# Two starting places for streamed weight tiles: a block that moves its weights through the array finds them 32 bytes further than a block that loads them

## The chip, the cores and the metric

The kernel runs on one core of a Trainium2 chip. The metric is device time in microseconds (us), here the median of three runs. Instructions on TensorE (PE) come in pairs: a weight load puts a 128x128 tile into the array (the loaded, or stationary, operand), and a matmul then sends the other operand through it (the moving operand), 256 or 512 columns in this kernel. On-chip memory (SBUF) has 128 partitions; an address in this text is a byte offset within each partition, the same in all 128.

## The reference

One transformer-like stack on 256 tokens of width 2048, all in float32: a first block (a gated delta rule and an RWKV-7 recurrence side by side, cross-attention to 256 memory tokens, a squared-ReLU MLP) and a second one (dilated and neighbourhood attention). Nearly all the arithmetic is products with large weight matrices:

```python
y = xn @ w_in[l]                                   # 2048 x 7472, then the two recurrences ("mixers")
h = h + mixed @ w_out[l]
h = h + _cross_attention(hn, mn, wq, wk, wv, wo)   # four 2048 x 2048 matrices
h = h + jnp.square(jax.nn.relu(hn @ mlp_w_up[l])) @ mlp_w_down[l]   # 2048 x 8192 and back
...
h = jnp.einsum('bsd,de->bse', x, w_in[layer])      # second block, 2048 x 8192
out = jnp.einsum('bse,ed->bsd', y, w_out[layer])
```

## The kernel before, in words

**Blocks and halves.** Every weight matrix is cut into blocks of 2048 rows by 512 columns (`block_table`, line 123; a few are smaller); 91 blocks run one after the other. A block is streamed in halves of two 128-row tiles. Its weights arrive by DMA, two halves at a time, in one of four slots `weights_raw` (`sync_stream`, line 631). Float32 is kept by splitting every operand in two numbers: ScalarE copies a half into one of four `weights_head` tiles in a rounded 32-bit format (`scalar_split`, line 664), VectorE writes what is left, raw minus head, into `weights_rest` (`vector_split`, line 675), which lies over the same bytes as `weights_raw`. Activations are split in the same way, into a head and a rest tile. TensorE makes three products for each pair of tiles (head by head, head by rest, rest by head; `tensor_block`, line 687) and adds them up in PSUM.

**Two ways round.** The field `flip` of a block says which operand is loaded. Where it is True (line 713), a 128x128 piece of the weights is loaded and 256 columns of activations move through it: `w_in`, `xattn_wk`, `xattn_wq`, `mlp_w_up` and three quarters of `w_in_2`. Where it is False (line 716), 128x128 pieces of activations are loaded and 512 columns of weights move: `xattn_wv`, `w_out`, `xattn_wo`, `mlp_w_down`, the other quarter of `w_in_2`, and `w_out_2`.

**Which activations.** `operand_of` (line 682) picks the tile: `operand_head`/`operand_rest` for most blocks; `second_operand_*` for `xattn_wq` and `mlp_w_up`; `mlp_hidden_*` for `mlp_w_down`.

**Where the tiles lie.** `Room.take` (line 335) places tiles one behind the other and rounds each start up to a multiple of 32 bytes. The weight tiles come first, at 16512 = 129 x 128, and their sizes are multiples of 128 bytes. Rows inside the big tiles are 512, 1024 or 2048 bytes apart, so every piece that a matmul reads starts at the place of its tile modulo 128.

**Order.** In the first stage and in the attention of the second block, a hand-written table (`ORDER`) weaves the steps of the recurrences or heads between the matmuls of the blocks; in between, blocks run without a break. ScalarE and VectorE split four halves ahead of TensorE (`RING`), and SyncE fetches a slot as soon as TensorE is done with it (the wait on `used`, line 641).

Of the kernel before, what the change touches and what calls it, by code (L numbers as in the profile page):

```python
# [8 lines left out]
F32 = mybir.dt.float32  # L9
F32R = mybir.dt.float32r  # L10
# [5 lines left out]
P = 128  # L16
# [4 lines left out]
SLOT_K = 4  # L21
COLS = 512
HALF_K, SLOTS, RING = 2, 4, 4
# [12 lines left out]
LORA = LORA_W + LORA_A + LORA_G  # L36
# [120 lines left out]
BLOCKS = block_table()  # L157
HALVES = BLOCKS[-1].half + BLOCKS[-1].halves
OF_HALF = [b for b, block in enumerate(BLOCKS) for _ in range(block.halves)]
# [169 lines left out]
class Room:  # L329
# [2 lines left out]
    def __init__(self, nc):  # L332
        self.nc, self.at, self.top = nc, (nc.sbuf_base + 31) // 32 * 32, 0

    def take(self, name, *shape, dt=F32):
        size = math.prod(shape[1:]) * (2 if dt == BF16 else 4)
        tile = self.nc.alloc_sbuf_tensor_at(name, list(shape), dt, offset=self.at)
        self.at = (self.at + size + 31) // 32 * 32
        self.top = max(self.top, self.at)
        return tile  # L340
# [26 lines left out]
class Program:  # L367
# [21 lines left out]
    def tiles(self, room):  # L389
        take = room.take  # L390

        at = room.at
        self.raw = [take(f"weights_raw{j}", P, SLOT_K, COLS) for j in range(SLOTS)]
        room.at = at
        self.rest = [take(f"weights_rest{j}", P, SLOT_K, COLS, dt=F32R) for j in range(SLOTS)]
        self.head = [take(f"weights_head{k}", P, HALF_K, COLS, dt=F32R) for k in range(RING)]
        self.operand = take("operand_head", P, KT, T, dt=F32R), take("operand_rest", P, KT, T, dt=F32R)
        self.cst = take("constants", P, N_CONST)
        self.par = take("parameters", P, 2 * P)
        self.junk = take("junk", P, D, dt=BF16)  # L400
        self.ss, self.rstd = take("square_sums", P, 4), take("rstd", P, 4)
        self.minus_half = take("minus_half", P, 16)
        self.diag = take("diagonals", P, NT, P)
        self.sq_parts, self.norm_scale, self.rstd_wide = take("square_parts", P, NT, 4), take("norm_scales", P, 2, NT), take("rstd_wide", P, T)
        self.a_dt = take("a_log_dt_bias", P, 2, GDN_H)
        base = room.at

        self.lora = take("lora", P, 3, T)
        self.rbuf = take("rwkv_rkv", P, 24, T)
        silu = room.at  # L410
        self.before = [take(f"before_silu{g}", P, 2, T) for g in range(2)]
        self.y_out = [take(f"silu_out{c}", P, T) for c in range(4)]

        room.at = silu
        self.mem_part = [take(f"mem_quarter{k}", P, NT, COLS) for k in range(2)]
        self.filt, self.half_tanh = take("filtered", P, T), take("half_tanh", P, T)
        self.filt_w = take("filter_taps", P, 4, 4)
        mixing = room.at

        self.x_nat = take("x", P, NT, D)  # L420
        self.rows = take("parameter_rows", P, 2, P)
        self.t5, self.dil = take("t5_bias", 32, AH), take("dilated", 32, 4 * T)
        self.t5_tab = take("t5_table", AH, 2 * T)
        self.rpb, self.na_tab = take("rpb", AH, 7, 31), take("na_table", AH, 7, P)
        room.at = mixing
        self.mem_nat = take("mem", P, NT, D)

        room.at = mixing
        self.gdn_tiles(lambda name, *shape: take("gdn_" + name, P, *shape))
        self.rw_tiles(room, lambda name, *shape: take("rw_" + name, P, *shape))  # L430

        room.at = base
        self.h = take("h", P, NT, D)
        later = room.at

        self.second = take("second_operand_head", P, KT, T, dt=F32R), take("second_operand_rest", P, KT, T, dt=F32R)
        behind = room.at
        self.xk, self.xv, self.qh = take("xa_k_T", P, KT, T), take("xa_v", P, NT, D), take("xa_head_q_T", P, XD // P, T)
        self.e, self.e_T = take("xa_weights", P, NT, T), take("xa_weights_T", P, NT, T)
        self.mx, self.den = take("xa_max", P, NT), take("xa_sum", P, NT)  # L440

        room.at = behind
        self.relu = [take(f"mlp_relu{g}", P, 2, T) for g in range(2)]
        self.hid = [take("mlp_hidden_" + x, P, KT, T, dt=F32R) for x in ("head", "rest")]

        self.fin_gain = take("norm_final_rows", P, D)

        room.at = later
        half_w = AH * AD
        self.part = [dict(qk=take(f"att_qk_T_{n}", P, 16, T), v=take(f"att_v_{n}", P, NT, half_w),  # L450
                          g=take(f"att_gate_T_{n}", P, 8, T)) for n in "ab"]
        self.g_tanh = take("att_gate_tanh", P, 2, T)
        stats = [[take(f"att_{name}{k}", P, 2, NT) for name in ("max", "sum")] for k in range(2)]
        wide = lambda x: x.rearrange("p (a i) t -> p a i t", a=2)
        k_a = self.part[0]["qk"][:, 8:16, :]
        ps = self.ps

        self.sets = [(take("att_scores", P, 2, NT, T), take("att_weights_T", P, 2, NT, T), *stats[0],
                      [ps[k] for k in (2, 3, 2, 3, 4)]),
                     (wide(k_a[:, 0:4, :]), wide(k_a[:, 4:8, :]), *stats[1], [ps[k] for k in (5, 6, 5, 6, 7)])]  # L460

        room.at = later
        self.ln_rows, self.normed = take("ln_rows", P, 2, D), take("ln_normed", P, NT, D)
        self.ln_sums, self.ln_mean = take("ln_sums", P, NT, D // COLS), take("ln_mean", P, NT)
        assert room.top <= self.nc.sbuf_usable_end, room.top
# [165 lines left out]
    def sync_stream(self, first, last):  # L631
        sp = self.sp
        for l in range(first, last):
            yield l
            block, slot = BLOCKS[OF_HALF[2 * l]], l % SLOTS
            part = 2 * l - block.half
            first = block.row + part * HALF_K * P
            rows = slice(first, first + SLOT_K * P)
            w = self.w[block.weights]
            if l >= SLOTS:  # L640
                sp.wait_ge(self.used, 2 * (l - SLOTS) + 2)
            if TABLES_FROM <= l < TABLES_FROM + 2 * AH and l % 2 == 0:
                self.sync_table((l - TABLES_FROM) // 2)
            if block.cols == COLS:
                sp.dma_start(self.raw[slot][:, :, :],
                             w[rows, block.col:block.col + COLS].rearrange("(k p) n -> p k n", p=P)) \
                    .then_inc(*self.weights_arrived[slot].inc())
                continue

            sp.dma_start(self.raw[slot][:, :, 0:LORA],  # L650
                         w[rows, LORA_COL:LORA_COL + LORA].rearrange("(k p) n -> p k n", p=P)) \
                .then_inc(*self.weights_arrived[slot].inc())
            sp.dma_start(self.raw[slot][:, :, LORA:3 * P],
                         w[rows, 4 * GDN_W:4 * GDN_W + 96].rearrange("(k p) n -> p k n", p=P)) \
                .then_inc(*self.weights_arrived[slot].inc())

    def half_tiles(self, n):

        cols = BLOCKS[OF_HALF[n]].cols
        rows = slice(n % 2 * HALF_K, (n % 2 + 1) * HALF_K)  # L660
        return (self.raw[n // 2 % SLOTS][:, rows, 0:cols], self.head[n % RING][:, :, 0:cols],
                self.rest[n // 2 % SLOTS][:, rows, 0:cols])

    def scalar_split(self, n):
        if n >= HALVES:
# [1941 lines left out]
```

## Time and profile before

| | |
|---|---|
| median of 3 runs | 2440.38 us (2440.34 to 2445.35) |
| profiled execution, its own time | 2441.47 us |
| its span, first to last instruction | 2440.2 us |
| TensorE matmuls busy | 2364.6 us (97%) |
| VectorE, ScalarE, GpSimd busy | 57%, 44%, 7% |
| mean granted TensorE clock | 0.995 |

Matmuls overlap in the trace: a record lasts some 160 ns longer than the distance to the start of the next one, and its end is modelled. The rate of TensorE is therefore read from starts, not from durations. A line of the timeline is one instruction: its start in us, its duration in us, engine, line, operation, output and inputs (tile numbers are left out), partitions by columns.

### The profile page before, as it was taken

To read this page: it belongs to the slowest core of one execution; us is meant where nothing else is said; L and a number is where in the kernel's file an instruction comes from. 1 tells how busy PE (TensorE), PEld (TensorE's weight loads), DVE (VectorE), ACT (ScalarE), POOL (GpSimd) and SP (SyncE) were. 2 spreads that over 40 slices of the span, in tenths; PEclk is the share of its full clock that TensorE was granted. 3 is DMA by queue.
4 is the path that set the end of the run, shared out by engine and by line. 5 is a ranking of instruction groups with operands and counts; after the bars stand their busy time and mean duration, and the time that the engine had idled before them with its cause. 6 is when DMAs were issued, how large, how long until landed. Compare 5 with 4: busy or idle time off the path is not lost.

```text
span 2440.2 us, 42693 instructions
## 1 busy us (share of the span) xinstructions
PE 2364.6 (97%) x18594; PEld 2112.4 (87%) x18594; DVE 1379.1 (57%) x1988; ACT 1071.8 (44%) x1651; POOL 169.5 (7%) x204
## 2 busy tenths in 40 slices
PE   6999999999999999999999999999999999999995
PEld 6999999979887778988997997997997998989874
DVE  4478685665556545445544444444445555666666
ACT  5444454444444444344443443443444444545542
POOL 0010212221111000000000000000000000000001
PEclk9999999999999999999999999999999999999998
DMA  6545445534443575445655665555564555566553
GB/s 228 175 145 180 134 147 164 157 93 143 132 140 113 162 277 179 143 145 173 207 188 177 189 189 175 188 190 176 187 190 159 185 177 185 177 190 187 168 177 123
DMA packets 233335, 415.75 MB, mean 170 GB/s; under 512 B 28409, under 2 KB 49404, under 8 KB 231868
## 3 DMA queue, kind: packets, MB, share of 16 engines
q1 hardware_dynamic: 213708, 385.39, 49.7%
q10 hardware_dynamic: 19440, 27.64, 3.3%
q8 instruction: 146, 2.39, 0.4%
q14 instruction: 41, 0.34, 0.0%
HBM read 402.41 MB, written 18.44 MB: 172 GB/s over the span
## 4 chain that ended last, share of the span: by engine, by line
PE 89%; DVE 5%; ACT 3%; issue 1%; DMA 1%; SPq 0%; ACTq 0%; POOL 0%; DVEq 0%; POOLq 0%
PE bank L713 47%; PE bank L716 29%; ACT weights_head L673 2%; DVE weights_rest L680 2%; PE bank L1554 1%; PE bank L1564 1%; PE bank L1561 1%; PE bank L1990 1%; PE bank L2006 1%; PE bank L1881 1%; PE bank L1897 1%; PE bank L1265 1%; PE bank L1259 1%; PE bank L1998 1%; PE bank L1537 0%
## 5 line engine op out<-in xcount | busy, mean ns | idle before, releaser
L680 DVE TENSOR_TENSOR weights_rest<-weights_raw,weights_head 128x1024 fp32r<-128x1024 f32 (+1 forms) x696 | 852.0, 1225 | 814.6 <-ACT weights_head L673 803.4
L673 ACT ACTIVATE weights_head<-weights_raw 128x1024 fp32r<-128x1024 f32 (+1 forms) x696 | 735.1, 1057 | 1051.3 <-PE bank L713 567.4
L713 PE MATMUL bank<-operand_head,weights_head 128*128 128x256 f32 x1968 | 584.7, 297 | 5.4 <-DVE weights_rest L680 2.7
L713 PE MATMUL bank<-operand_rest,weights_head 128*128 128x256 f32 x1968 | 556.0, 283 | 0.0
L713 PE MATMUL bank<-operand_head,weights_rest 128*128 128x256 f32 x1968 | 555.8, 282 | 0.0
L713 PEld LDWEIGHTS bank<-operand_head,weights_head 128*128 128x128 f32 x1968 | 375.7, 191 | 27.5 <-issue 11.2
L713 PEld LDWEIGHTS bank<-operand_rest,weights_head 128*128 128x128 f32 x1968 | 376.3, 191 | 0.5
L713 PEld LDWEIGHTS bank<-operand_head,weights_rest 128*128 128x128 f32 x1968 | 375.9, 191 | 0.0
L713 PE MATMUL bank<-second_operand_head,weights_head 128*128 128x256 f32 x1280 | 360.9, 282 | 2.1 <-DVE h L765 1.3
L713 PE MATMUL bank<-second_operand_rest,weights_head 128*128 128x256 f32 x1280 | 358.0, 280 | 0.0
L713 PE MATMUL bank<-second_operand_head,weights_rest 128*128 128x256 f32 x1280 | 356.4, 278 | 0.0
L716 PE MATMUL bank<-weights_head,operand_head 128*128 128x512 f32 x640 | 258.1, 403 | 11.9 <-DVE weights_rest L680 3.8
L716 PE MATMUL bank<-weights_head,operand_rest 128*128 128x512 f32 x640 | 250.4, 391 | 0.0
L716 PE MATMUL bank<-weights_rest,operand_head 128*128 128x512 f32 x640 | 250.1, 391 | 0.0
L713 PEld LDWEIGHTS bank<-second_operand_head,weights_head 128*128 128x128 f32 x1280 | 240.4, 188 | 4.6 <-DVE weights_rest L680 4.2
L713 PEld LDWEIGHTS bank<-second_operand_rest,weights_head 128*128 128x128 f32 x1280 | 240.7, 188 | 0.2
L713 PEld LDWEIGHTS bank<-second_operand_head,weights_rest 128*128 128x128 f32 x1280 | 240.6, 188 | 0.0
L716 PE MATMUL bank<-weights_head,mlp_hidden_head 128*128 128x512 f32 x512 | 203.6, 398 | 5.1 <-DVE h L765 5.1
L716 PE MATMUL bank<-weights_head,mlp_hidden_rest 128*128 128x512 f32 x512 | 202.5, 396 | 0.0
L716 PE MATMUL bank<-weights_rest,mlp_hidden_head 128*128 128x512 f32 x512 | 202.5, 395 | 0.0
L716 PEld LDWEIGHTS bank<-weights_head,operand_head 128*128 128x128 f32 x640 | 120.5, 188 | 45.7 <-DVE weights_rest L680 13.8
L716 PEld LDWEIGHTS bank<-weights_head,operand_rest 128*128 128x128 f32 x640 | 120.4, 188 | 26.1
(388 smaller groups left out, 2362.8 us busy)
## 6 DMA issues: line engine op xcount, KB each, us to landing
weights_raw<-in_w_in_dram SPq DMA_DIRECT2D x120, 1024.0 KB, 5.3
weights_raw<-in_mlp_w_up_dram SPq DMA_DIRECT2D x64, 1024.0 KB, 5.3
weights_raw<-in_mlp_w_down_dram SPq DMA_DIRECT2D x64, 1024.0 KB, 5.1
weights_raw<-in_w_out_dram SPq DMA_DIRECT2D x32, 1024.0 KB, 5.2
weights_raw<-in_xattn_wk_dram SPq DMA_DIRECT2D x16, 1024.0 KB, 6.4
weights_raw<-in_xattn_wv_dram SPq DMA_DIRECT2D x16, 1024.0 KB, 5.6
weights_raw<-in_xattn_wq_dram SPq DMA_DIRECT2D x16, 1024.0 KB, 5.1
weights_raw<-in_xattn_wo_dram SPq DMA_DIRECT2D x16, 1024.0 KB, 5.1
```

What stands on the lines that cost most here:

```text
L673: self.act.activation(head, raw, ACT.Copy).then_inc(self.head_made, 1)
L680: self.dve.tensor_tensor(rest, raw, head.bitcast(F32), ALU.subtract).then_inc(self.rest_made, 1)
L713: m = pe.matmul(bank[:, o:o + T], w[:, k, c * P:(c + 1) * P], x[:, kt, :], **kw)
L716: m = pe.matmul(bank[:, :], x[:, kt, g * P:(g + 1) * P], w[:, k, :], **kw)
L1259: m = pe.matmul(b1[r, i * C:(i + 1) * C], self.level[l % 2][r, i, :], self.xq[r, 0, i, :], start=True, stop=True)
L1265: pe.matmul(b2[r, i * C:(i + 1) * C], self.xq[r, 1, i, :], self.yy[r, i, :], start=True, stop=True)
L1554: m = pe.matmul(bx[r, n * C:(n + 1) * C], self.lvr[l % 2][r, n, :], self.xr[r, n, :], start=True, stop=True)
L1561: pe.matmul(by[r, n * C:(n + 1) * C], self.qr[r, n, :], self.yr[r, n, :], start=True, stop=True)
L1564: m = pe.matmul(by[r, (4 + n) * C:(5 + n) * C], self.yr[r, n, :], self.qr[r, n, :], start=True, stop=True)
L1881: m = pe.matmul(b0[:, i * T:(i + 1) * T], self.qh[:, c, i * P:(i + 1) * P], self.xk[:, n * (XD // P) + c, :], start=c == 0, stop=c == XD / ...
L1897: m = pe.matmul((b2, b3)[c // 2][:, (c % 2) * T:(c % 2 + 1) * T], self.xv[:, k, at:at + P], self.e_T[:, k, :], start=k == 0, stop=k == NT - 1)
L1990: m = pe.matmul(b[a][:, i * T:(i + 1) * T], q[c, i * P:(i + 1) * P], k_[c, :], start=True, stop=True)
```

## The change

`take` gets an optional place modulo 128 (`past`). The twelve weight tiles are each made 32 bytes longer (8 more float32 per partition) and start at a multiple of 128. Each gets two views: for blocks that load their weights (`flip` True) the view begins at the tile's start, for blocks that move them it begins 8 elements, 32 bytes, later. The DMA, both splits and the matmuls of a block use the view of its `flip`. All tiles behind the weights move by 928 bytes, so their places modulo 128 go up by 32.

```diff
-    def take(self, name, *shape, dt=F32):
+    def take(self, name, *shape, dt=F32, past=None):
+
+        if past is not None:
+            self.at = (self.at - past + P - 1) // P * P + past
         size = math.prod(shape[1:]) * (2 if dt == BF16 else 4)
...
         at = room.at
-        self.raw = [take(f"weights_raw{j}", P, SLOT_K, COLS) for j in range(SLOTS)]
+        raw = [take(f"weights_raw{j}", P, SLOT_K * COLS + 8, past=0) for j in range(SLOTS)]
         room.at = at
-        self.rest = [take(f"weights_rest{j}", P, SLOT_K, COLS, dt=F32R) for j in range(SLOTS)]
-        self.head = [take(f"weights_head{k}", P, HALF_K, COLS, dt=F32R) for k in range(RING)]
+        rest = [take(f"weights_rest{j}", P, SLOT_K * COLS + 8, dt=F32R, past=0) for j in range(SLOTS)]
+        head = [take(f"weights_head{k}", P, HALF_K * COLS + 8, dt=F32R, past=0) for k in range(RING)]
+        place = lambda x, flip: x[:, 0 if flip else 8:x.shape[1] - 8 * flip].rearrange("p (k n) -> p k n", n=COLS)
+        self.raw, self.rest, self.head = ({flip: [place(x, flip) for x in tiles] for flip in (True, False)}
+                                          for tiles in (raw, rest, head))
         self.operand = take("operand_head", P, KT, T, dt=F32R), take("operand_rest", P, KT, T, dt=F32R)
...
-                sp.dma_start(self.raw[slot][:, :, :],
+                sp.dma_start(self.raw[block.flip][slot][:, :, :],
                              w[rows, block.col:block.col + COLS].rearrange("(k p) n -> p k n", p=P)) \
...
-        cols = BLOCKS[OF_HALF[n]].cols
+        cols, flip = BLOCKS[OF_HALF[n]].cols, BLOCKS[OF_HALF[n]].flip
         rows = slice(n % 2 * HALF_K, (n % 2 + 1) * HALF_K)
-        return (self.raw[n // 2 % SLOTS][:, rows, 0:cols], self.head[n % RING][:, :, 0:cols],
-                self.rest[n // 2 % SLOTS][:, rows, 0:cols])
+        return (self.raw[flip][n // 2 % SLOTS][:, rows, 0:cols], self.head[flip][n % RING][:, :, 0:cols],
+                self.rest[flip][n // 2 % SLOTS][:, rows, 0:cols])
```

The order of instructions is the same on every engine, and so are their shapes and waits. What is different is where operands start. Worked out from the layout, in bytes modulo 128 (loaded operand, moving operand), with the number of matmuls:

| blocks | matmuls | columns | before | after |
|---|---|---|---|---|
| weights loaded, `operand_*` moves (`w_in`, `xattn_wk`, 12 of `w_in_2`) | 5904 | 256 | 0, 0 | 0, 32 |
| weights loaded, `second_operand_*` moves (`xattn_wq`, `mlp_w_up`) | 3840 | 256 | 0, 32 | 0, 64 |
| `operand_*` loaded, weights move (`xattn_wv`, `w_out`, `xattn_wo`, 4 of `w_in_2`, `w_out_2`) | 1920 | 512 | 0, 0 | 32, 32 |
| `mlp_hidden_*` loaded, weights move (`mlp_w_down`) | 1536 | 512 | 32, 0 | 64, 32 |

## Rows read from the trace of the kernel before

**Rows 1.** The page: TensorE's busy line, and the chain that ended last.

```profile
PE 2364.6 (97%) x18594; PEld 2112.4 (87%) x18594; DVE 1379.1 (57%) x1988; ACT 1071.8 (44%) x1651; POOL 169.5 (7%) x204
...
PE 89%; DVE 5%; ACT 3%; issue 1%; DMA 1%; SPq 0%; ACTq 0%; POOL 0%; DVEq 0%; POOLq 0%
PE bank L713 47%; PE bank L716 29%; ACT weights_head L673 2%; DVE weights_rest L680 2%; PE bank L1554 1%; PE bank L1564 1%; PE bank L1561 1%; PE bank L1990 1%; PE bank L2006 1%; PE bank L1881 1%; PE bank L1897 1%; PE bank L1265 1%; PE bank L1259 1%; PE bank L1998 1%; PE bank L1537 0%
```

**Rows 2.** TensorE's longest waits, 200 to 850 us: total us, times, longest.

```profile
PE bank L960 <- DVE operand_rest L985: 2.2, 2, 1.8
PE bank L1251 <- DVE gdn_inverse L1417: 1.3, 1, 1.3
```

**Rows 3.** Timeline, `w_in_2`: first and last of 63 matmuls in unbroken order.

```profile
1931.77 0.28 PE L713 MATMUL bank<-operand_head,weights_head 128*128 128x256 f32 x1
...
1939.21 0.28 PE L713 MATMUL bank<-operand_head,weights_rest 128*128 128x256 f32 x1
```

**Rows 4.** Timeline, first `mlp_w_up` stage: first and last of 64 matmuls.

```profile
1199.82 0.28 PE L713 MATMUL bank<-second_operand_head,weights_rest 128*128 128x256 f32 x1
...
1207.17 0.28 PE L713 MATMUL bank<-second_operand_head,weights_rest 128*128 128x256 f32 x1
```

**Rows 5.** Timeline, second `mlp_w_up` stage: first and last of 63 matmuls.

```profile
1368.79 0.28 PE L713 MATMUL bank<-second_operand_rest,weights_head 128*128 128x256 f32 x1
...
1376.10 0.28 PE L713 MATMUL bank<-second_operand_head,weights_head 128*128 128x256 f32 x1
```

**Rows 6.** Timeline, `w_in_2`, weights moving: first and last of 33 matmuls.

```profile
1951.66 0.39 PE L716 MATMUL bank<-weights_head,operand_head 128*128 128x512 f32 x1
...
1958.92 0.39 PE L716 MATMUL bank<-weights_head,operand_rest 128*128 128x512 f32 x1
```

**Rows 7.** Timeline, first `mlp_w_down` stage: first and last of 32 matmuls.

```profile
1303.21 0.40 PE L716 MATMUL bank<-weights_head,mlp_hidden_rest 128*128 128x512 f32 x1
...
1310.45 0.40 PE L716 MATMUL bank<-weights_head,mlp_hidden_head 128*128 128x512 f32 x1
```

**Rows 8.** Chain of waits in order of time: start us, us, what, instructions.

```profile
1346.69 90.71 PE bank L713 x768
...
1460.22 19.85 PE bank L716 x84
...
1480.15 1.07 ACT weights_head L673
...
1481.24 1.22 DVE weights_rest L680
...
1482.47 0.67 DVE h L765
```

**Rows 9.** Timeline, `xattn_wq`: first and last of 63 matmuls.

```profile
956.73 0.28 PE L713 MATMUL bank<-second_operand_head,weights_head 128*128 128x256 f32 x1
...
963.96 0.28 PE L713 MATMUL bank<-second_operand_head,weights_rest 128*128 128x256 f32 x1
```

**Rows 10.** Groups by line: ScalarE's and VectorE's writes of two operand tiles; busy, mean ns.

```profile
L817 ACT ACTIVATE operand_head<-bank,parameters 128x256 fp32r<-128x256 f32 x16 | 6.7, 470 | 8.5 <-PE bank L808 8.1
L879 ACT ACTIVATE second_operand_head<-bank,parameters 128x256 fp32r<-128x256 f32 x32 | 12.4, 469 | 0.0
...
L906 DVE SCALAR_TENSOR_TENSOR second_operand_rest<-bank,parameters,second_operand_head 128x256 fp32r<-128x256 f32 x32 | 13.2, 474 | 0.0
...
L828 DVE SCALAR_TENSOR_TENSOR operand_rest<-bank,parameters,operand_head 128x256 fp32r<-128x256 f32 x16 | 7.0, 480 | 4.0 <-ACT operand_head L817 3.9
```

**Rows 11.** The DMA queue's waits, and issues of one weight matrix with us to landing.

```profile
SPq L645 <- PE bank L716: 805.0, 140, 11.3
...
weights_raw<-in_mlp_w_down_dram SPq DMA_DIRECT2D x64, 1024.0 KB, 5.1
```

More of the change, by code:

```diff
@@ L648, in sync_stream @@
                 continue
-            sp.dma_start(self.raw[slot][:, :, 0:LORA],
+            sp.dma_start(self.raw[block.flip][slot][:, :, 0:LORA],
                          w[rows, LORA_COL:LORA_COL + LORA].rearrange("(k p) n -> p k n", p=P)) \
                 .then_inc(*self.weights_arrived[slot].inc())
-            sp.dma_start(self.raw[slot][:, :, LORA:3 * P],
+            sp.dma_start(self.raw[block.flip][slot][:, :, LORA:3 * P],
                          w[rows, 4 * GDN_W:4 * GDN_W + 96].rearrange("(k p) n -> p k n", p=P)) \
```

## The prediction

> **What bounds the kernel now.** The page comes first [rows 1]: TensorE's matmuls cover 97% of the span, and the chain that ended last is 89% TensorE, 76% in the two weight-matmul lines alone (47% L713, 29% L716). The waits come second: from 200 to 850 us, where the recurrences are woven in, TensorE's longest wait for another engine totals 2.2 us [rows 2]. So the time is the number of matmuls times the distance between two starts, and this distance is what the change can touch. I read it third, from the timeline in unbroken stretches, as last start minus first start over the number of steps:
>
> - `operand` moving, places (loaded, moving) 0, 0: (1939.21 - 1931.77) / 62 = 120.0 ns [rows 3]
> - `second_operand` moving, 0, 32: 7.35 / 63 = 116.7 ns in the first up stage [rows 4], 7.31 / 62 = 117.9 ns in the second [rows 5]
> - weights moving over `operand`, 0, 0: 7.26 / 32 = 226.9 ns [rows 6]
> - weights moving over `mlp_hidden`, 32, 0: 7.24 / 31 = 233.5 ns [rows 7]
>
> The same instruction with the same shapes has two speeds, and tile and place change together: with 256 columns the pair that lies 32 bytes apart is 2 to 3 ns faster, with 512 columns it is 6 to 7 ns slower. The step at 0, 0 is a steady 120 or 227; at a distance of 32 bytes it alternates (timeline lines of 116, 118, 119 in turn).
>
> The Trainium skill ("TensorE: Matmul & The Clock Gate", Part 2, step 1) says that TensorE reads its moving operand and its next weights through two independent SBUF ports, so that a load takes nothing from a running matmul. By that rule the place would not matter and the time stays at 2440.4; rows 3 to 7 speak against it, unless something else than the place makes the difference. I keep it as a rival.
>
> **The change part by part.** It adds and removes no instruction, DMA or wait; it only moves starts. The question is which property of the two places decides, because after the change the pairs are 0, 32 (`operand` moving), 0, 64 (`second_operand` moving), 32, 32 (weights over `operand`) and 64, 32 (weights over `mlp_hidden`). The rows know places 0 and 32 only. My choice is that the distance of the two places decides, and repeats after 64 bytes, so that 64 acts as 0. The reason is that both kinds of block change their speed where the distance becomes 32, whichever operand is shifted. Then:
>
> 1. *`operand` moving in `w_in_2`:* 12 blocks x 192 = 2304 matmuls go from 120.0 to the 117.4 of the other tile (116.7 in two fifths of its steps, 117.9 in the rest). 2304 x 2.6 ns = -6.0 us. TensorE hardly waits there; all of it lies on the path.
> 2. *`operand` moving in `w_in` and `xattn_wk`:* 3600 matmuls, at most 3600 x 2.6 = -9.4 us. About one step in seven is broken by a matmul of the recurrences, and the recurrences' own chains on VectorE and ScalarE do not get faster, so a quicker TensorE can meet them before they are ready. The lower bound is nothing, if every one of them is late; since TensorE's waits are so small now [rows 2], I take a little over half, -5.3 us.
> 3. *`second_operand` moving:* 4 up stages x 768 matmuls fall to 120.0. A stage of 768 takes 90.71 us now [rows 8] and would take 768 x 0.120 + 0.1 = 92.2 us, +1.5 us for each of three stages; the first, at 116.7, loses 768 x 3.3 = 2.5 us. `xattn_wq`, at 7.23 / 62 = 116.6 [rows 9], loses as much on 768 matmuls, less the few broken steps, 2.4 us. Sum +9.4 us. Nothing covers it. If 0, 64 is instead as good as 0, 32, this is nothing, and that is a bound.
> 4. *Weights over `operand`* (1920 matmuls): distance 0 before and after, nothing. Bounds: 1920 x 6.6 ns = +12.7 us if a shared place of 32 has the slow step of rows 7; a gain of 2 to 3 ns a step, -4 to -6 us, if a moving operand at 32 is as good here as in rows 4.
> 5. *Weights over `mlp_hidden`* (1536 matmuls): distance 32 before and after, nothing. Bounds: if only the loaded operand's 32 made rows 7 slow, it is gone, and a step falls to 226.9 or, with the gain of item 4, to some 224. Of this only 84 in 96 steps of a block count: a block's path runs over 84 matmuls (19.85 us), then through the split of ScalarE (1.07), that of VectorE (1.22) and the addition into `h` (0.67), and only then the next block starts [rows 8]. 1536 x 84/96 x 6.6 to 9.5 ns = -8.9 to -12.8 us. In the other direction nothing in the trace is slower than rows 7.
> 6. *Splits at a shifted place:* nothing. ScalarE takes 470 ns to write `operand_head` at place 0 and 469 for `second_operand_head` at 32, VectorE 480 and 474 for the rests [rows 10]. If they became slower after all, only the 1.07 and 1.22 of item 5 would show.
> 7. *DMA to a shifted place:* nothing. A slot of `mlp_w_down` lands in 5.1 us, and the queue waited 805 us in all for TensorE to release slots [rows 11]; a slot is asked for three slots ahead, 3 x 24 x 233.5 ns = 16.8 us. Landing could take three times as long before TensorE saw it.
>
> Sum: -6.0 - 5.3 + 9.4 = -1.9 us. The profiled execution took 2441.47 us by its own time, 1.1 above the median of the three runs; 2441.47 - 1.9 = 2439.6, which against the median is **2438.5 us**. By the Trainium skill's rule it would be 2440.4.
>
> **Rivals.**
>
> *Sixty-four is not like zero* (the pattern repeats after 128 bytes or more). Then item 3 falls away, and the up stages stay near 90.7 us. For it: nothing in the trace stands at 64. Against: nothing either; 64 is the smaller choice. -6.0 - 5.3 = -11.3: 2429 us.
>
> *Each place counts for itself.* A loaded operand off the 64-byte mark costs 6.6 ns (rows 7), a moving one off the mark gains 2 to 3 ns (rows 4, 5). For it: two numbers explain all five rows, as the distance does. Then item 3 stays, item 5 gives -8.9 to -12.8, and item 4 gives 1920 x (6.6 - 2.6) = +7.7. Sum -1.9 + 7.7 - 10.9 = -5 us, with ends at -8 and -2: 2432 to 2438, middle 2435.
>
> *The steady step needs both at the mark* (the other side). The even 227 of rows 6 is seen only with both places at 0. If 32, 32 loses it, every matmul of item 4 pays 6.6 ns: +12.7 us at most, some +11 us with the first blocks, which are broken by the recurrences, left out. Items 1 to 3 and 5 as forecast: -1.9 + 11 = +9: 2449 us. It decides as soon as steps over `operand` average more than 229 ns, since 1920 x 2 ns would undo the forecast's gain. For it: a shared shift of both operands occurs nowhere in the trace.
>
> *The change does nothing.* The speeds could belong to the tiles, their data or the neighbouring work, not to the place. For it: first and later up stages differ by 1.2 ns with the places unchanged [rows 4, 5]. Against: 120 and 227 repeat in stages that have nothing else in common. 2440.4 us.
>
> **How the numbers follow.** A measurement of this kernel tells about 0.2%, 4.9 us, from no change. The forecast gets 0.40 (its own range, from items 2 and 3: 2433 to 2443; 0.18 of it below 2435.5, 0.20 within, 0.02 above), *sixty-four is not like zero* 0.17 (all faster), *each place for itself* 0.18 (0.10 faster, 0.08 same), *both at the mark* 0.15 (0.13 slower, 0.02 same), *nothing* 0.10 (same). That is 0.45 faster, 0.40 same, 0.15 slower. The range runs from 2426, under the second case by the rest of item 2, to 2450, over the slower rival; it leaves out combinations of the ends.
>
> **What would show it.** Right: steps of 116 to 118 ns in `w_in` and `w_in_2`, a flat 120 and stages of 92.2 us in `mlp_w_up`, 227 over `operand`, 233 over `mlp_hidden`, ScalarE's and VectorE's splits as long as before. Up stages still at 90.7 us: the first rival. `mlp_w_down` under 228 ns with `w_out` above 228: the second. `w_out` at 231 or more with `mlp_w_down` unchanged: the third. All four as before: the last. A weight DMA of more than 15 us, with TensorE waiting for VectorE behind it, would make items 6 and 7 wrong. Steps in `w_in` that fall while its stage (31 to 534 us) stays as long would make item 2 its lower bound.

## The result, and the profile after

The changed kernel takes 2425.08 us (median of 6 runs, 2423.19 to 2427.57), the kernel before 2442.6 us in the same comparison (6 runs, 2440.34 to 2445.35). The ratio is 0.9932, 95% interval 0.9922 to 0.9942: 0.7% faster, 1 us below the forecast range (2426 to 2450). The profiled execution took 2426.87 us by its own time, its span is 2425.6 us.

The chain of waits of the changed kernel, in order of time (start us, us, what, instructions), second to fourth `mlp_w_up` stage and one block of `mlp_w_down`; below them one block of `w_in_2` whose weights move, first in the kernel before, then all four in the changed one:

```profile
1343.64 87.30 PE bank L720 x768
...
1453.75 19.83 PE bank L723 x84
...
1522.91 87.30 PE bank L720 x768
...
1702.19 87.31 PE bank L720 x768
```

```profile
1949.50 22.06 PE bank L716 x96
```

```profile
1935.43 22.44 PE bank L723 x96
2040.12 22.46 PE bank L723 x96
2144.77 22.46 PE bank L723 x96
2249.12 22.46 PE bank L723 x96
```

L720 and L723 are the lines that were L713 and L716. A stage of 768 matmuls of `mlp_w_up` took 90.71 us [rows 8] and takes 87.30, where 92.2 was forecast. A block of `mlp_w_down` keeps its 84 matmuls (19.85, now 19.83). A block of `w_in_2` with moving weights took 22.06 us for its 96 matmuls and takes 22.46 now.

The timeline where `operand` moves in `w_in_2`, and in `xattn_wq` (first and last of 65 and of 66 matmuls in unbroken order):

```profile
1918.35 0.28 PE L720 MATMUL bank<-operand_head,weights_head 128*128 128x256 f32 x1
...
1925.86 0.28 PE L720 MATMUL bank<-operand_rest,weights_head 128*128 128x256 f32 x1
```

```profile
957.73 0.28 PE L720 MATMUL bank<-second_operand_head,weights_rest 128*128 128x256 f32 x1
...
965.09 0.28 PE L720 MATMUL bank<-second_operand_rest,weights_head 128*128 128x256 f32 x1
```

7.51 / 64 = 117.3 ns, where it was 120.0 [rows 3], and 7.36 / 65 = 113.2, where it was 116.6 [rows 9]. TensorE's many short waits between the blocks of `mlp_w_down` (5.1 us in all before, too), ScalarE's splits (1060 ns each before, too) and the landing of a weight DMA are those of before:

```profile
PE bank L723 <- DVE h L772: 5.1, 12, 0.4
```

```profile
L680 ACT ACTIVATE weights_head<-weights_raw 128x1024 fp32r<-128x1024 f32 x688 | 729.0, 1060 | 1037.6 <-PE bank L720 546.4 <-PE bank L723 473.4 <-DMA weights_raw<-in_w_in_dram 5.7
```

```profile
weights_raw<-in_mlp_w_down_dram SPq DMA_DIRECT2D x64, 1024.0 KB, 5.1
```

By stages (from the first weight matmul of one to that of the next, read from the trace): `mlp_w_up` 90.6, 90.5, 90.5, 90.5 to 88.0, 87.1, 87.1, 87.1 (-12.8 us), `xattn_wq` -1.5, `w_in` -3.0, `xattn_wk` -0.8, `w_in_2` -2.1, `mlp_w_down` -0.1; `xattn_wv`, `w_out`, `xattn_wo`, `w_out_2` +0.4, +3.1, +1.1, +0.8. The sum is -14.9; the first weight matmul starts 0.3 us later, which makes the -14.6 us by which the spans differ.

Of the +3.1 us of `w_out`, some 2 are not the step. The chain waits there for `h` to land, and 36 matmuls follow (before, then changed):

```profile
855.53 9.56 DMA h<-in_x_dram
...
866.39 9.87 PE bank L716 x36
```

```profile
852.31 10.15 DMA h<-in_x_dram
...
863.76 11.41 PE bank L723 x36
```

TensorE was idle for 3.8 us before and 4.3 us now, and then 5 steps before and 12 now take 427 ns, at a granted clock of 0.50 (the level of 1.2 GHz). This stage takes 99.3 to 100.5 us in five of the variants below whose step in it is the same (*g*, *h*, *k*, *l*, *m*, 227.3 ns), so its waits vary by about a microsecond without any help from the step; no run shows that the change caused these 2 us.

In what follows a *step* is the mean distance between the starts of two weight matmuls that follow each other directly and without a wait, over the whole trace at the full clock. Four groups of blocks have a step of their own:

| step, ns | `operand` moves | `second_operand` moves | weights over `operand` | weights over `mlp_hidden` |
|---|---|---|---|---|
| steps counted | some 5320 | some 3800 | some 1750 | 1502 |
| before | 119.7 | 117.4 | 227.9 | 233.3 |
| changed | 117.9 | 113.6 | 231.0 | 233.3 |

So two of the four groups did not do what the forecast said: the pair 0, 64 is faster than both 0, 0 and 0, 32, and the pair 32, 32 is slower than 0, 0.

### The profile page after: what moved, and what is told of

The parts are those of the page before. It is cut to its first block, busy times and chain, and to the rows that moved or that the text cites. A ratio compares the mean times of both kernels' runs of the same rounds, so it can differ in the third digit from the quotient of the medians.

```text
span 2425.6 us, 42693 instructions
## 1 busy us (share of the span) xinstructions
PE 2348.2 (97%) x18594; PEld 2090.1 (86%) x18594; DVE 1378.2 (57%) x1988; ACT 1072.1 (44%) x1651; POOL 169.5 (7%) x204
## 4 chain that ended last, share of the span: by engine, by line
PE 89%; DVE 5%; ACT 3%; issue 1%; DMA 1%; SPq 0%; ACTq 0%; POOL 0%; DVEq 0%; POOLq 0%
PE bank L720 46%; PE bank L723 29%; ACT weights_head L680 2%; DVE weights_rest L687 2%; PE bank L1561 1%; PE bank L1571 1%; PE bank L1568 1%; PE bank L1997 1%; PE bank L2013 1%; PE bank L1888 1%; PE bank L1904 1%; PE bank L1272 1%; PE bank L1266 1%; PE bank L2005 1%; PE bank L1544 1%
## 5 line engine op out<-in xcount | busy, mean ns | idle before, releaser
L720 PE MATMUL bank<-operand_head,weights_head 128*128 128x256 f32 x1968 | 580.8, 295 | 5.8 <-DVE weights_rest L687 2.7
L720 PE MATMUL bank<-operand_rest,weights_head 128*128 128x256 f32 x1968 | 551.8, 280 | 0.0
L720 PE MATMUL bank<-operand_head,weights_rest 128*128 128x256 f32 x1968 | 551.6, 280 | 0.0
L720 PEld LDWEIGHTS bank<-operand_head,weights_head 128*128 128x128 f32 x1968 | 370.7, 188 | 27.9 <-issue 11.5
L720 PEld LDWEIGHTS bank<-operand_rest,weights_head 128*128 128x128 f32 x1968 | 371.2, 189 | 0.5
L720 PEld LDWEIGHTS bank<-operand_head,weights_rest 128*128 128x128 f32 x1968 | 370.0, 188 | 0.0
L720 PE MATMUL bank<-second_operand_head,weights_head 128*128 128x256 f32 x1280 | 355.7, 278 | 2.2 <-DVE h L772 1.3
L720 PE MATMUL bank<-second_operand_rest,weights_head 128*128 128x256 f32 x1280 | 353.7, 276 | 0.0
L720 PE MATMUL bank<-second_operand_head,weights_rest 128*128 128x256 f32 x1280 | 353.6, 276 | 0.0
L723 PE MATMUL bank<-weights_head,operand_head 128*128 128x512 f32 x640 | 260.6, 407 | 12.2 <-DVE weights_rest L687 4.3
L723 PE MATMUL bank<-weights_rest,operand_head 128*128 128x512 f32 x640 | 252.6, 395 | 0.0
L723 PE MATMUL bank<-weights_head,operand_rest 128*128 128x512 f32 x640 | 252.1, 394 | 0.0
L720 PEld LDWEIGHTS bank<-second_operand_head,weights_head 128*128 128x128 f32 x1280 | 240.4, 188 | 4.7 <-DVE weights_rest L687 4.1
L720 PEld LDWEIGHTS bank<-second_operand_rest,weights_head 128*128 128x128 f32 x1280 | 240.3, 188 | 0.2
L720 PEld LDWEIGHTS bank<-second_operand_head,weights_rest 128*128 128x128 f32 x1280 | 240.3, 188 | 0.0
L723 PE MATMUL bank<-weights_head,mlp_hidden_head 128*128 128x512 f32 x512 | 203.8, 398 | 5.1 <-DVE h L772 5.1
L723 PE MATMUL bank<-weights_rest,mlp_hidden_head 128*128 128x512 f32 x512 | 202.5, 395 | 0.0
L723 PE MATMUL bank<-weights_head,mlp_hidden_rest 128*128 128x512 f32 x512 | 202.4, 395 | 0.0
L723 PEld LDWEIGHTS bank<-weights_head,operand_head 128*128 128x128 f32 x640 | 120.9, 189 | 48.2 <-DVE weights_rest L687 13.9
L723 PEld LDWEIGHTS bank<-weights_head,operand_rest 128*128 128x128 f32 x640 | 120.8, 189 | 28.3
```

The costliest lines, as they stand in the source:

```text
L720: m = pe.matmul(bank[:, o:o + T], w[:, k, c * P:(c + 1) * P], x[:, kt, :], **kw)
L723: m = pe.matmul(bank[:, :], x[:, kt, g * P:(g + 1) * P], w[:, k, :], **kw)
```

## The experiments

Each variant sets five numbers: where loaded and moving weights start in their tile, and the places of `operand`, `second_operand` and `mlp_hidden`. The diffs are against the changed kernel; where a variant only changes numbers of the one before, that line alone is shown. Not shown is that the weight tiles are made 128 bytes longer instead of 32 (512 in the last three variants), so that the views have room; in the first four variants and in *i_spacing_alone* they stay 8320 and 4224 bytes apart, as in the changed kernel. In the variants the lines L720 and L723 are L721 and L724.

**One part undone, the other alone.** In *a_one_view* the moving weights lie at 0 again and the activation tiles stay where the change put them; in *b_only_view* the moving weights stay at 32 and the activation tiles go back.

```diff
-        place = lambda x, flip: x[:, 0 if flip else 8:x.shape[1] - 8 * flip].rearrange("p (k n) -> p k n", n=COLS)
+        start = {True: 0 // 4, False: 0 // 4}
+        place = lambda x, flip: x[:, start[flip]:x.shape[1] - 32 + start[flip]].rearrange("p (k n) -> p k n", n=COLS)
...
-        self.operand = take("operand_head", P, KT, T, dt=F32R), take("operand_rest", P, KT, T, dt=F32R)
+        self.operand = take("operand_head", P, KT, T, dt=F32R, past=32), take("operand_rest", P, KT, T, dt=F32R)
...
-        self.second = take("second_operand_head", P, KT, T, dt=F32R), take("second_operand_rest", P, KT, T, dt=F32R)
+        self.second = take("second_operand_head", P, KT, T, dt=F32R, past=64), take("second_operand_rest", P, KT, T, dt=F32R)
...
-        self.hid = [take("mlp_hidden_" + x, P, KT, T, dt=F32R) for x in ("head", "rest")]
+        self.hid = [take("mlp_hidden_" + x, P, KT, T, dt=F32R, past=64) for x in ("head", "rest")]
```

> Undoes one part of the change: the moving weights start at 0 again, the tiles behind them keep their places of the changed kernel (operand 32, second operand 64, hidden 64). New pairs (loaded, moving): 32, 0 over operand and 64, 0 over hidden; the blocks that load weights are as in the changed kernel (117.9 and 113.35 ns a step). Theory 1 (the distance of the two places modulo 128 decides, 64 is best): 233 ns over operand, as the pair 32, 0 had in the kernel before, and over hidden well under 227, about 220; total about 2415 us. Theory 2 (the place of the moving operand alone decides): 227 ns in both, total about 2411 us. If the view is what the gain came from, the total goes back above 2435.

Measured: 2429.27 us, ratio to before 0.9944 (0.9931 to 0.9956). Steps, in the order of the table above, 118.1, 113.9, 233.4, 231.3. The view that gives the change its name is worth at most a few us: without it `mlp_w_down` gains 2 ns a step and the blocks over `operand` lose 2. Both theories fall where they speak of `mlp_hidden`: the pair 64, 0 takes neither 220 nor 227.

In *b_only_view* `start` is `{True: 0 // 4, False: 32 // 4}` and the places of the three tiles are 0, 32, 32.

> The other part alone: the moving weights start at 32, the activation tiles are put back to their places before (operand 0, second operand 32, hidden 32). The blocks that load weights are as before (120.0 and 117.4 ns). New pairs: 0, 32 over operand, 32, 32 over hidden. Theory 1 (distance): 233 ns over operand, 231 over hidden as 32, 32 has it in the changed kernel; about 10 us slower than the kernel before, 2450 us. Theory 2 (moving place alone): 231 to 233 ns in both, since 32, 32 and 64, 32 had 231 and 233; 2450 us too. Both say that the view for itself is a loss.

Measured: 2447.58 us, ratio 1.0023 (1.0014 to 1.0032): slower than the kernel before. Steps 118.9, 118.1, 233.1, 230.9. With the view alone the kernel loses, as both theories said, but the view is not the reason: *i_spacing_alone*, further down, has the same tiles without the view and loses as much. And the pair 0, 0, where `operand` moves, has 118.9 here and 119.7 before, although its places modulo 128 are the same: in `w_in` and `w_in_2` a step of exactly 120 was 83% of the unbroken ones before, and is 32% here. Something that both theories leave out had changed too.

**All pairs 64 apart, and the same with loaded and moving exchanged.** *c_all_64* has `start = {True: 0 // 4, False: 0 // 4}` and 64 for all three tiles; *e_load_64* has `{True: 64 // 4, False: 64 // 4}` and 64, 0, 0.

> All weights at 0, all three activation tiles at 64, so every pair is 0, 64 or 64, 0. Theory 1 (distance): 113.4 ns in all blocks that load weights, and the same best distance where weights move, about 220 ns instead of 227 to 233; some 45 us faster than the changed kernel, about 2380 us. Theory 2 (moving place alone): 113.4 ns where activations move, but 227 where weights move from 0; about 2400 us.

Measured: 2407.98 us, ratio 0.9860 (0.9846 to 0.9873). Steps 115.0, 113.8, 231.3, 231.4. Where weights are loaded, 64 apart is good for `operand` too: `w_in`, `xattn_wk` and `w_in_2` are 14 us shorter than in the changed kernel, most of the 17 us between the two. Where weights move it is not: 231, neither 220 nor 227.

> All weights at 64, operand at 64, second operand and hidden at 0: pairs 64, 64 (operand moving), 64, 0 (second operand moving), 64, 64 (over operand), 0, 64 (over hidden). Theory 1 (distance): 120 ns where operand moves, 113.4 where the second operand moves, 227 over operand, about 220 over hidden. Theory 2 (moving place alone): the other way round, 113.4 where operand moves from 64 and 120 where the second operand moves from 0. The total is of less use: about 2415 us by theory 1, about 2430 us by theory 2.

Measured: 2428.99 us (one run). Steps 118.9, 113.8, 230.6, 231.3. The pair 64, 0 is as fast as 0, 64, and 64, 64 is slow: for loaded weights it is the distance, not the place of the moving operand. Theory 2 falls; theory 1 holds for 256 columns within about 1 ns (118.9 where it said 120) and not for 512.

**The spacing of the weight tiles.** The changed kernel and these four have one thing in common that no theory had: the padded tiles. Before, tiles were 8192 and 4096 bytes apart, all at the same place modulo 512. The change makes them 8320 and 4224 bytes apart, 65 x 128 and 33 x 128, so the distance of a pair goes up and down by 128 from tile to tile. Theory S of the expectations says that this costs the steady 227; theory M says that 227 needs both operands at a place of 0. Four kernels test this. *i_spacing_alone* has the places of the kernel before (weights 0, tiles 0, 32, 32, modulo 128) in padded tiles. *h_change_even* has the change's own places, *g_even_64* has distance 64 for loaded and 0 for moving weights (`start = {True: 0 // 4, False: 64 // 4}`, tiles 64, 64, 64), *j_96_and_128* two more distances (weights 0, tiles 96, 128, 128), all three with

```diff
-            self.at = (self.at - past + P - 1) // P * P + past
+            self.at = (self.at - past + 511) // 512 * 512 + past
```

> The kernel before with its places modulo 128 (weights 0 in both views, operand 0, second operand and hidden 32), but with widened weight tiles that start at multiples of 128 (8320 and 4224 bytes apart). Theory S: over operand 231 ns instead of 227, 118.9 instead of 120 where operand moves, about 118 where the second operand moves; about 2446 us. Theory M, or any theory that knows places modulo 128 only: 227, 120 and 117.4 as in the kernel before, 2442 us.

Measured: 2447.14 us, ratio 1.0025 (1.0016 to 1.0035). Steps 118.9, 118.1, 230.6, 233.5. Places modulo 128 as before, and yet 231 instead of 227 over `operand`: the wider spacing alone does it, and costs 0.25%, as much as *b_only_view* lost.

> The changed kernel's own places (weights 0 and 32, operand 32, second operand and hidden 64), but every weight tile starts at a multiple of 512. Theory S: the pair 32, 32 over operand is back at 227 ns, hidden stays at 233, loaded weights at 117.4 and 113.4; about 2418 us. Theory M: 231 over operand as in the changed kernel, 2425 us.

Measured: 2429.4 us, ratio 0.9953 (0.9939 to 0.9966; the interval of the changed kernel, 0.9922 to 0.9942, just touches it), where theory S gave 2418. Steps 117.3, 116.9, 227.8, 233.3. Theory S is right about 32, 32: with even spacing it has its 227. But the second operand lost its 113.6. The chain of waits shows how:

```profile
1343.83 87.28 PE bank L721 x768
...
1523.12 90.69 PE bank L721 x768
...
1705.82 90.69 PE bank L721 x768
```

One of these stages runs at 87.3 us and two at 90.7, with the same places in all and a granted clock of 1.00 in all three.

> All weight tiles start at multiples of 512 (as the unpadded tiles of the kernel before all lay at one place modulo 512); loaded weights at 0, moving weights at 64, all activation tiles at 64. Where weights are loaded the distance is 64 as in the kernel with all tiles at 64; where weights move it is 0, now the same for every tile. Theory S (the widened tiles of the change are 8320 and 4224 bytes apart, so that the distance of a pair alternates by 128 from tile to tile, and this broke the steady 227): 113.4 to 114 ns where weights are loaded, 227 in both kinds where they move, about 2395 us. Theory M (227 needs both operands at the mark 0): 231 ns where weights move, about 2408 us.

Measured: 2424.38 us, ratio 0.9928 (0.9916 to 0.9941). Steps 117.5, 116.6, 227.8, 227.1. `mlp_w_down`, at 233 in both kernels of the change, is down to 227, as theory S said. The loaded weights fall short of 113.4 again, and again by stages:

```profile
1341.15 90.69 PE bank L721 x768
...
1521.75 87.28 PE bank L721 x768
...
1698.94 90.69 PE bank L721 x768
```

> A survey of two more distances, with weight tiles at multiples of 512: weights at 0 in both views, operand at 96, second operand and hidden at 128. If a distance counts by its size modulo 128, so that 96 is like 32: 117.4 ns where operand moves, 233 over operand; and 128 is like 0: 120 where the second operand moves, 227 over hidden. If the period is longer (theory S): second operand and hidden at 128 take other values, 118 and 231 to 235 ns.

Measured: 2459.6 us (one run). Steps 119.8, 118.8, 234.1, 232.4. A distance of 128 is not like 0 (118.8 and 232.4, not 120 and 227) and 96 is not like 32 (119.8, not 117.4). The forecast had counted modulo 64.

**Both at once.** If even spacing keeps 227 where weights move, and changing distances keep 113.4 where they are loaded, each view can have its own: *k_both* puts tile j's loaded weights at 128 x j, its moving weights at 64 and all activation tiles at 64, in tiles that start at multiples of 512. *l_step_256* instead moves every second tile by 256 in both views (`256 * (j % 2)` and `64 + 256 * (j % 2)`).

```diff
-        place = lambda x, flip: x[:, 0 if flip else 8:x.shape[1] - 8 * flip].rearrange("p (k n) -> p k n", n=COLS)
-        self.raw, self.rest, self.head = ({flip: [place(x, flip) for x in tiles] for flip in (True, False)}
+        start = {True: lambda j: (128 * j) // 4, False: lambda j: (64) // 4}
+        place = lambda x, j, flip: x[:, start[flip](j):x.shape[1] - 128 + start[flip](j)].rearrange("p (k n) -> p k n", n=COLS)
+        self.raw, self.rest, self.head = ({flip: [place(x, j, flip) for j, x in enumerate(tiles)] for flip in (True, False)}
```

> Weight tiles at multiples of 512; in tile j (0 to 3) of each ring the loaded weights start at 128 x j, the moving weights at 64; all activation tiles at 64. So where weights are loaded the distance is 64 and alternates by 128 from tile to tile, as in the kernel with all tiles at 64; where they move it is 0 for every tile. Theory A (a step to another distance from tile to tile takes TensorE out of the rhythm of 118 ns and into that of 113.4; the same distance for every tile keeps the 227): 113.5 ns where the second operand moves, 114 to 115 where operand moves, 227 where weights move; 2408 - 1759 x 4 ns - 1508 x 84/96 x 4.3 ns = about 2395 us. Theory B (the rhythm of 113.4 or 118 is met by chance at the start of a stage, as one up stage in four had 113.4 in the evenly spaced kernel): some up stages at 90.5 us, others at 87.1, about 2415 us.

Measured: 2398.5 us, ratio 0.9819 (0.9806 to 0.9832): 44 us under the kernel before and the fastest of all. Steps 115.0, 113.9, 227.8, 227.1. The `mlp_w_up` stages keep the short rhythm, and the blocks of `w_in_2` with moving weights are back at 22.06:

```profile
1330.33 87.42 PE bank L721 x768
...
1507.67 87.28 PE bank L721 x768
...
1684.88 87.42 PE bank L721 x768
```

```profile
1915.46 22.06 PE bank L724 x96
2017.90 22.06 PE bank L724 x96
```

Theory A gave 2395, theory B 2415 with some stages of 90.5: the run speaks for A.

> As the evenly spaced kernel with distances 64 and 0, but in every second tile of each ring both the loaded and the moving weights lie 256 bytes further. If the places count modulo 256, nothing differs from the evenly spaced kernel: 227 ns where weights move, 113.4 or 117.8 by stage where they are loaded; about 2422 us. If they count modulo 512 or more, the step of 256 acts as the step of 128: about 231 ns where weights move and, by theory A, 113.4 where they are loaded; about 2410 us.

Measured: 2422.99 us (one run). Steps 117.4, 116.8, 227.9, 227.2, and stage by stage what *g_even_64* has, the short stage in the same place:

```profile
1341.80 90.69 PE bank L721 x768
...
1522.43 87.28 PE bank L721 x768
...
1699.62 90.69 PE bank L721 x768
```

A step of 256 does nothing where a step of 128 does: in these kernels places count modulo 256. A second pair says the same: modulo 512, `second_operand` and `mlp_hidden` lay 288 bytes from the weights in the kernel before, and in *h_change_even* `operand` and `mlp_hidden` lie 32 from them, with the same steps (117.4 and 117.3, 233.3 and 233.3).

**Alternation or 192.** Distances of 64 that alternate by 128 are 64 and 192 modulo 256; the last kernel has 192 throughout (`start = {True: 0 // 4, False: 192 // 4}`, tiles 192, 192, 192, even spacing).

> The evenly spaced kernel with 192 instead of 64: loaded weights at 0, moving weights and all activation tiles at 192, weight tiles at multiples of 512. Where the tiles alternate by 128, the distance alternates between 64 and 192, so it is open whether the alternation or the 192 brings the rhythm of 113.4. If 192 does it by itself: 113.4 to 114 ns in all four up stages (87.1 us each) and about 2400 us. If the alternation does it: as with 64, up stages of 90.5 us and some of 87.1, about 2420 us. 227 where weights move in both cases.

Measured: 2409.77 us (one run). Steps 115.8, 115.6, 227.9, 227.0.

```profile
1335.54 87.30 PE bank L721 x768
...
1512.70 90.70 PE bank L721 x768
...
1693.31 87.30 PE bank L721 x768
```

Two short stages of the three shown, one long: 192 alone does not settle it either. Only the kernels whose distance alternates between 64 and 192 (the changed one, *a*, *c*, *e*, *k*) have no `mlp_w_up` stage over 88.5 us: all 20 of their stages are short, and 5 of the 16 in the four kernels with an even 64 or 192 (*g*, *h*, *l*, *m*). Theory B's chance does not explain that. It holds for these long unbroken stages only: in `xattn_wq`, which attention matmuls break up, the same five kernels have stretches of either rhythm and average 114.6 to 115.3 ns, and in `xattn_wk` *c* and *k* average 116.6.

All steps together, by distance (place of the activations minus place of the weights, modulo 256 bytes; steps in ns; in brackets the kernels):

| distance | spacing | weights loaded, 256 columns | weights move, 512 columns |
|---|---|---|---|
| 0 | even | 119.7 (before) | 227 to 228 (before, g, h, k, l, m) |
| 32 | even | 117.3 to 117.4 (before, h) | 233.3 (before, h) |
| 64 | even | some 113.4 or some 117.8, by `mlp_w_up` stage (g, h, l) | not tried |
| 96 | even | 119.8 (j) | 234.1 (j) |
| 128 | even | 118.8 (j) | 232.4 (j) |
| 192 | even | some 113.4 or some 117.8, by `mlp_w_up` stage (m) | not tried |
| 0 and 128 | alternating | 118.9 (b, e, i) | 230.6 to 231.0 (changed, b, e, i) |
| 32 and 160 | alternating | 117.9 to 118.1 (changed, a, b, i) | 233.3 to 233.5 (changed, a, i) |
| 96 and 224 | alternating | not tried | 233.1 (b) |
| 64 and 192 | alternating | 113.6 to 115.0 (changed, a, c, e, k) | 231.3 to 231.4 (a, c, e) |

A rival that no variant tests is that TensorE collides with what the other engines write, whose tiles moved too. The traces speak against it. In the kernel before, steps during which VectorE, ScalarE or GpSimd work all the time average as much as steps in which all three rest (119.7 and 119.7 ns where `operand` moves, 233.3 and 233.3 over `mlp_hidden`), and steps with and without DMA packets under way do so too (119.7 and 119.7, 233.3 and 233.3). In the other kernels busy and resting engines make a difference of -1.8 to +1.3 ns, either way; so this rival is unlikely, not excluded.

## Why the prediction was wrong

**The step that failed is item 3**, the choice "that 64 acts as 0". It gave +9.4 us (stages of 92.2 us). Measured: stages of 87.3, 14.3 us gained in `mlp_w_up` and `xattn_wq` together, an error of 24 us in one term. *j_96_and_128* and *l_step_256* show the period to be 256, not 64. The first rival, *sixty-four is not like zero*, is one half of what happened: it let the stages stay at 90.7.

**The other half is the spacing of the tiles**, which no item and no rival had. The forecast, like the table of places ahead of it, counted places modulo 64 or 128, where 8320 and 4224 vanish; modulo 256 the changed pairs alternate, 32 and 160, 64 and 192, 128 and 0. *h_change_even* has the change's places without that. Against the kernel before, its `w_in_2` is 5.1 us shorter and `w_in` with `xattn_wk` 5.3 us (forecast 6.0 and 5.3), `mlp_w_down` and the stages over `operand` are the same but for 1.0 us in `w_out`, and item 3 comes to -1.9 us; its 2429.4 us is the first rival's 2429. So of the 14.3 us, 1.9 come without the alternation (one short stage of four) and some 12 with it.

**Item 4 failed as well**, in the other direction and for the same reason. "Distance 0 before and after, nothing" is 231 instead of 227 a step, and the four stages over `operand` became 5.4 us longer (some 2 of them the wait and the clock in `w_out`), `w_in_2`'s share not counted (380 steps x 4 ns = 1.6 us). The third rival gave this place and its sign, and its deciding point (229 ns) was passed; its reason is refuted. The shared place 32, 32 runs at 227.8 in *h_change_even*; what costs the 4 ns is the spacing of 8320 and 4224 bytes (*i_spacing_alone*).

**Items 1 and 2** had the right sign and were somewhat too large: 117.85 for the forecast's 117.4, so 2200 unbroken steps x 1.94 = -4.3 us instead of -6.0 in `w_in_2`, and -3.8 instead of -5.3 in `w_in` and `xattn_wk`. That most of TensorE's gain among the recurrences is not lost in their chains holds further on: *c_all_64* shortens `w_in` by 9.6 us, of the 2530 x (119.7 - 115.2) = 11.4 that its unbroken steps give.

**Item 5** has the right number, 233.3 before and after, and its reason holds only in part: the distance does not stay 32 but alternates between 32 and 160, which costs as much as an even 32 (*h_change_even*, 233.3). The second rival, *each place for itself*, which wanted 224 to 227 there, falls. **Items 6 and 7** were right: ScalarE's split takes 1060 ns, VectorE's 1229, a slot of `mlp_w_down` lands in 5.1 us, as before. The last rival, *the change does nothing*, falls with the ratio's interval and the step of 113.6 instead of 117.4.

By terms, the forecast sum was -6.0 - 5.3 + 9.4 + 0 + 0 = -1.9; the profile shows about -4.3 - 3.8 - 14.3 + 5.0 - 0.1 and the +2.0 of `w_out`, together -15.5, against -14.6 between the spans (the stage `w_in_2` gained 0.6 us less than its unbroken steps give, and the first weight matmul came 0.3 us later). That the time lies only 1 us below the range is luck: the error of 24 us in item 3 was met by some 10 us of errors the other way.

The Trainium skill's rule ("TensorE: Matmul & The Clock Gate", Part 2, step 1: the port of the moving operand and that of the weight load are independent, a load takes no read bandwidth from a matmul) would have left the time as it was. The trace does not agree with what this makes of the time: the same 256-column step runs from 113.4 to 120 ns and the same 512-column step from 227 to 234, with nothing changed but where the tiles start.

What stays open: why the distances have this order (whether at those ports or elsewhere, no run shows), and why a stage with even spacing falls into the long or the short rhythm. The runs show that the rhythm differs from stage to stage at one and the same place, and that alternating distances of 64 and 192 give the short one in every `mlp_w_up` stage. An alternation by an amount other than 128 was not tried, each variant has one trace, and *e*, *j*, *l* and *m* were timed once.

## What to carry to other kernels

Where a kernel is bound by 32-bit matmuls that each load new weights, where the two operands start is worth a look: of the distances tried here, 64 bytes, changing by 128 from tile to tile, was best for 256 columns, and 0 modulo 256 for 512 columns, together 44 us of 2443 (1.8%). A pad that is put in for one operand moves every tile behind it and changes the spacing of its own ring; lay out all starts modulo 256 before and after, and read the step of each group of blocks from starts in the timeline. And where the trace holds only two values of a property, a period for it is a guess: the range has to reach to the cases in which it is another.

## What was not expected of the hardware

In these kernels the step of a 256-column matmul with a new weight load each time depends on the distance of the two operands' places modulo 256 bytes, from 113.4 ns (64 or 192) to some 120 (0 or 96). At 64 and 192 it has two rhythms, some 113.4 and some 117.8, and nearly all of a stage of 768 matmuls stays in the one that it fell into (87.3 or 90.7 us). The kernel before has two as well, at a distance of 32: 116.7 in `xattn_wq` and the first `mlp_w_up` stage and 117.8 in the other three [rows 4, 5, 9]. A 512-column matmul had its even 227 ns only where the distance is 0 modulo 256 for every tile (an even 64 or 192 was not tried); a distance that alternates between 0 and 128 costs 3 to 4 ns in each step. Loaded and moving can be exchanged: 64, 0 has the 113.8 of 0, 64.
